# Splitting the warm-up matmuls: eight ahead of the first transposes, twelve behind the modulation, in place of 28 behind it

**Trace summary.** The page is one execution under the profiler, slowest core; times in us unless marked ns, Lnnn a source line. Parts: engine busy times, 40 slices in busy tenths (PEclk is TensorE's granted clock), DMA queues, the critical chain, the costliest instruction groups (busy, mean ns, idle before and its releaser), DMA issues.

```text
span 559.9 us, 12803 instructions; the slowest of 8 cores (553.2 to 559.9 us)
## 1 busy us (share of the span) xinstructions
PE 504.5 (90%) x4097; PEld 264.0 (47%) x4097; DVE 391.2 (70%) x605; ACT 296.2 (53%) x404; POOL 333.6 (60%) x354
## 2 busy tenths in 40 slices
PE   0149998998999999999999999999999999999991
PEld 0134465446444465446544654464545554465440
DVE  2669546765999756985688567867587755759774
ACT  2343157744656338663856565744873395225641
POOL 7000056615725876786668665875588548739677
PEclk9999998998999999999999999999999999999996
DMA  8999999399932677359633953299127904590313
GB/s 148 195 182 158 183 243 233 67 175 171 266 71 106 162 169 209 76 153 170 209 76 108 220 204 52 102 209 245 25 90 198 184 2 114 113 303 2 115 76 150
DMA packets 68192, 83.03 MB, mean 148 GB/s; under 512 B 29952, under 2 KB 52096, under 8 KB 68000
## 3 DMA queue, kind: packets, MB, share of 16 engines
q1 hardware_dynamic: 52464, 63.80, 43.6%
q0 software_dynamic: 9904, 15.66, 18.2%
q10 hardware_dynamic: 5760, 2.76, 2.6%
HBM read 65.09 MB, written 16.78 MB: 146 GB/s over the span
## 4 chain that ended last, share of the span: by engine, by line
PE 59%; DMA 8%; another core or an unknown queue 7%; ACT 6%; issue 5%; POOL 5%; SPq 4%; DVE 3%; ACTq 1%; POOLq 1%; DVEq 0%
PE pF L429 33%; PE pF L500 15%; PE pF L451 5%; PE pF L474 3%; DMA hT<-xn 3%; DMA ubuf<-wtab 2%; SPq L334 2%; DMA xin<-x 2%; POOL xin L1297 1%; PE pF L463 1%; PE pF L460 1%; ACT xn L627 1%; DMA v<-vsrc 1%; POOL fball L1297 1%
## 5 line engine op out<-in xcount | busy, mean ns | idle before, releaser
L429 PE MATMUL pF<-hT,win 128*128 128x512 bf16 x1280 | 282.2, 379 | 2.7 <-ACT hT L647 2.7
L429 PEld LDWEIGHTS pF<-hT,win 128*128 128x128 bf16 x1280 | 124.4, 98 | 151.5 <-issue 4.7
L500 PE MATMUL pF<-wout,arena 128*128 128x512 bf16 x448 | 99.4, 379 | 0.4 <-ACT arena L682 0.4
L1297 POOL TENSOR_TENSOR fball<-fball,gpbt 128x1024 f32<-128x1024 f32 x28 | 68.5, 2447 | 31.3 <-ACT fball L701 31.3
L1299 POOL TENSOR_TENSOR fball<-fball,gpbt 128x1024 f32<-128x1024 f32 x28 | 67.8, 2422 | 4.0
L500 PEld LDWEIGHTS pF<-wout,arena 128*128 128x128 bf16 x448 | 43.3, 98 | 52.1 <-issue 1.2
L1270 POOL TENSOR_TENSOR scr<-ubuf 128x527 f32<-128x527 f32 x32 | 35.0, 1093 | 47.5 <-DVE arena L951 41.4
L627 ACT ACTIVATE xn<-xin,lstat 128x1024 bf16<-128x1024 f32 x32 | 38.7, 1242 | 31.6 <-POOL lstat L1249 25.8
L1245 POOL TENSOR_SCALAR lstat<-lstat 128x1 f32<-128x1 f32 x28 | 6.2, 223 | 82.1 <-DVE lstat L892 80.6
L951 DVE SCALAR_TENSOR_TENSOR arena<-scr,ubuf 128x512 bf16<-128x512 f32 x32 | 24.2, 757 | 41.6 <-POOL scr L1270 25.7
L911 DVE SCALAR_TENSOR_TENSOR vsrc<-pF,colt,arena 128x512 bf16<-128x512 f32 x32 | 36.6, 1152 | 18.1 <-PE pF L429 17.8
(11 more groups left out here) (135 smaller groups left out, 665.6 us busy)
## 6 DMA issues: line engine op xcount, KB each, us to landing
xin<-x SPq DMA_DIRECT2D x35, 512.0 KB, 8.5
fball<-x SPq DMA_DIRECT2D x28, 512.0 KB, 5.9
y<-fball SPq DMA_DIRECT2D x28, 512.0 KB, 3.2
win<-w_in POOLq DMA_DIRECT2D x5, 1024.0 KB, 51.3
arena<-arena SPq DMA_DIRECT2D x56, 64.0 KB, 2.5
v<-vsrc ACTq DMA_DIRECT2D x32, 68.0 KB, 3.8
v<-vsrc SPq DMA_DIRECT2D x32, 68.0 KB, 4.1
wout<-w_ada POOLq DMA_DIRECT2D x4, 512.0 KB, 16.5
```

The costliest lines, as they stand in the source:

```text
L429: ins = e.matmul(bk[:], lhsT=win[:, kc, m * 128:(m + 1) * 128], rhs=hT[k % 2][:, kc, :], start=(kc == 0), stop=(kc == 7))
L500: ins = e.matmul(bk[:], lhsT=lhs, rhs=wout[:, kc, h * 512:(h + 1) * 512], start=(kc == 0), stop=(kc == 7 and not bias_by_matmul(b, i)))
L1297: chain(e.tensor_tensor(out=fb(n), in0=fb(n), in1=gpbt[:, 0:D], op=ALU.mult))
```

**Starting point.**

| | before |
|---|---|
| median of 3 runs | 561.21 us (560.72 to 563.03) |
| profiled execution | 561.41 us |
| its span, slowest core (7) | 559.9 us |
| spans of the eight cores | 553.2 to 559.9 us |
| TensorE busy (matmuls) | 504.5 us, 90% |
| VectorE, ScalarE, GpSimd busy | 391.2, 296.2, 333.6 us |
| first input projection starts, core 7 | 47.95 us |
| first 32 matmuls of it, core 7 | 7.07 us |
| idle before the first statistics, core 7 | 2.39 us |

**Reference program.**

```python
def reference(x, c, w_ada, b_ada, w_in, b_in, ..., w_out, b_out, ln_post_g, ln_post_b):
    mod = jax.nn.silu(c) @ w_ada + b_ada                  # (4, 3072)
    shift, scale, gate = jnp.split(mod, 3, axis=-1)
    h = layer_norm(x) * (1.0 + scale[:, None, :]) + shift[:, None, :]
    proj = h @ w_in + b_in                                # 1024 -> 2560: u_a, z_a, glu_b, z_b
    u_a, z_a, glu_b, z_b = proj[..., :o1], proj[..., o1:o2], proj[..., o2:o3], proj[..., o3:]
    pooled = causal_multiscale_pool(u_a)
    y_a = jnp.einsum("bsgc,gcd->bsgd", pooled, w_pool) + b_pool
    y_a = y_a.reshape(...) * ls_pool * jax.nn.silu(z_a)
    v = glu_b[..., :D_CONV] * jax.nn.sigmoid(glu_b[..., D_CONV:])
    v = causal_depthwise_conv(v, w_dw, b_dw)              # width 31
    v = jax.nn.silu(layer_norm(v) * ln_conv_g + ln_conv_b)
    y_b = (v @ w_pw + b_pw) * jax.nn.silu(z_b)
    y = jnp.concatenate([y_a, y_b], axis=-1) @ w_out + b_out
    return layer_norm(DEEPNORM_ALPHA * x + gate[:, None, :] * y) * ln_post_g + ln_post_b
```

**Modification.** Eight of the wide matmuls are placed between `mod_rows(5)` and the first transposes, twelve behind `mod_rows(7)`. The other eight are dropped. The bank is the same; it is now claimed with `take`, which has nothing to wait for, since it is the seventh of eight banks to be used.

```diff
+            wide = onesbf[:].unsqueeze(1).broadcast_to([128, 4, 128])
+
+            def keep_busy(n):
+                for i in range(n):
+                    e.matmul(warm[:].rearrange("p (a b) -> p a b", b=128), lhsT=ident[:], rhs=wide,
+                             start=True, stop=True)
+
             for kc in range(6):
                 mod_rows(kc)
+            warm = take("sig", 0, 0)
+            keep_busy(8)
             for q in range(4):
                 transposes(0, q)
             mod_rows(6)
             mod_rows(7).then_inc(S["mod"], 1)
-
-            wide = onesbf[:].unsqueeze(1).broadcast_to([128, 4, 128])
-            for n in range(28):
-                e.matmul(bank("sig", 0, 0)[:].rearrange("p (a b) -> p a b", b=128), lhsT=ident[:], rhs=wide,
-                         start=True, stop=True)
+            keep_busy(12)
 
             for j in range(4):
                 in_proj("sig", 0, j, 12 + j)
```

**After the run.** The kernel needs nearly the same time, 0.37% more.

Twenty runs of each kernel gave 563.96 us median after the change and 562.19 us before. The ratio is 1.0037 with a 95% interval of 1.0021 to 1.0052: about 2.1 us slower.

The account below looks back on a forecast made before the run. TensorE was taken to bound the kernel from its first input projection on; of 3.2 us earlier warm-ups at most 1.4 us could be had, later waits absorbing part, leaving 0.5 us less: 560.7 us, range 559.0 to 562.8 us.

Parts of the forecast that it names:

- TensorE's queue up to the modulation: Before the first projection: transposes start 1.6 us later, regain 0.9 us; warm-ups end at 44.9 us, 3.2 us earlier.
- The gate: First projection's start: its weights, queued behind the modulation's, land near 46.5 us on the slowest core; at most 1.4 us gained.
- The idle gap and the clock: Before the first projection: TensorE idles about 1.6 us until the weights land, and its clock drops to 1.2 GHz.
- the strongest way to slower: At the first projection: after idling, its first 32 matmuls lose some 3 us at 1.2 GHz; 564 us, chance 0.09.
- Later waits absorb a part: After the first projection's start: waits such as 2.4 us before the statistics absorb part of the at most 1.4 us gain.
- Core 0 gains more: Start of the first projection: core 0, whose warm-ups took 8.44 us, gains more, but its span was already 6 us shorter.

**Why the prediction was wrong.**

The prediction had the kernel 0.5 us faster, at 560.7 us and at most 562.8 us, and put 0.81 on a time within 0.5% of before. The 0.37% measured lies within that, but it is a loss, of about 2.1 us, and the 563.96 us lie above the range.

The measured cause: twelve wide matmuls behind the modulation, in place of 28, end before the weights of the first projection land. TensorE stands idle for 2.1 to 4.2 us, and on 13 of 16 profiled cores the first 32 projection matmuls then take 8.0 to 9.6 us instead of 7.07 us, at a granted clock of 0.50 for a part of them. With 28 put back behind the modulation and the eight early ones kept, the ratio to the kernel before is 0.9987 (0.9953 to 1.0021), against 1.0037 (1.0021 to 1.0052) for the change, and 16 of 16 cores run the block at full rate. Over the dies that kept their full clock (mean granted clock above 0.98 on all four cores), the slowest of four cores takes 559.2 ± 0.6 us then, and 560.7 ± 0.6 us with twelve. These figures mix chips; on the one chip where both ran, the medians of all runs were 567.43 us with 28 and 570.95 us with twelve.

Point by point:

- **TensorE's queue up to the modulation: timing nearly right, one size off.** The prediction let half of the 32 transposes run at 2.4 GHz. On core 7 all did, in 1.95 us instead of 3.57 us, and so did cores 0, 1 and 4. The copies of the transposes by ScalarE, 4.03 us, then set when VectorE could scale hT: 46.5 us on core 7 where 45.9 us was forecast. This was hidden by the weights.
- **The gate: right in kind, wrong in size.** The prediction named the weights' transfer as the next gate, and from 5.9 us for 1024 KB, measured on another core, put its landing at 46.5 us on the slowest core, which left 1.4 us to gain. It landed at 47.8 us after the change, and at 47.7 us already before it, with the projection starting at 47.95 us. The gain to be had on the slowest core was 0.2 us, and the mean start of the eight cores moved by 0.35 us. The trace of before held that landing; the estimate from other transfers was not needed.
- **The idle gap and the clock: the step that failed.** The prediction started from the premise that work ahead of the first projection counts only by how much it moves that projection's start, and so its sum of 0.5 us less has no term for the clock that the idle time costs. The start moved by 0.35 us to the earlier side, and the time rose. The lost clock stood beside the sum, as the strongest way to slower, with a gap of 1.6 us, a loss of 3 us in the first block and 564 us; slower by over 0.5% got a chance of 0.09. The gap was 3.64 us on core 7, since the weights came 1.3 us later than estimated, the eight early matmuls ran partly at 2.4 GHz, and the twelve ended at 44.4 us instead of 44.9. The loss was 8.75 - 7.07 = 1.7 us. The time was 563.96 us; about 1 us of its distance from the 560.7 us forecast is the kernel before, 562.19 us in twenty runs and 561.21 us in the three known then. That the 564 us of this way were met is luck: the loss in the block was about half of what was priced, and the kernel before was 1 us longer than known. The mechanism was written down and priced, and then left out of the sum, although the same prediction had the wide matmuls ending 1.6 us before the weights landed.
- **Later waits absorb a part: borne out for a late start at full clock, not for the loss of the clock.** With 36 wide matmuls behind the modulation, and none ahead, the first block ended 1.6 us later than before, and the slowest core of a die that kept its clock took 559.1 us, against 559.9 us before on the same chip. The chain of waits of core 7 shows a possible reason. It does not run through the first block: from 61 us it goes from SyncE's load of x, which the program holds until a later part of the projection's weights has landed, to statistics and window sums. Chain after the change (start, length, what):

```profile
61.09 0.33 SPq L286
...
61.51 10.55 DMA xin<-x
```

The kernel before issues this load at 61.50 us.

- **Core 0 gains more: not borne out.** Its projection started 3.5 us earlier, as its wide matmuls no longer ran long, and at the full clock. Its span went from 553.8 to 557.5 us in the two profiles.

What stays open: the first block ended only 0.95 us later on the mean of the cores after the change, less than the 1.6 us with 36 wide matmuls, and at the first statistics the kernel before and the changed one both stood at 88.07 us. Yet the change is slower and the kernel with 36 is not. The mean granted clock of the changed kernel on the dies that kept their clock was 0.9879, that of the kernel before 0.9898 and that of the one with 36 matmuls 0.9902; 0.0019 of 558 us is 1.1 us. By which wait a loss at 50 us reaches the end was not found: by 210 us the eight cores of the kernel before stand 6.7 us apart (statistics at 207.0 to 213.7 us), and a profile of eight cores does not resolve 1 us in that. With no wide matmuls ahead and twelve behind, the slowest core took 563.6 ± 0.6 us on the 4 dies that kept their clock, 3.9 us more than before on the same chip, although only four of eight profiled cores had a slow first block; no run explains why this is more than the loss of the change. In the profiles of the change, core 7 with its slow block had a shorter span than before (558.0 and 559.9 us). That ending the wide matmuls early costs the time is shown; that it costs it through the first block's slow matmuls is argued only.

**What to carry to other kernels.**

Filler matmuls, whose result nobody reads, must last until what the next real group waits for has landed. Read that landing from the trace of the load itself, and not from the end of the filler or from the engine that a wait is put down to. Where the landing varies (45.6 to 47.8 us over the eight cores here), err on the long side: 36 matmuls instead of 28 cost nothing that could be measured, 12 with eight more ahead of the transposes cost 0.4%.

**What the runs showed of the hardware that was not expected.**

The length of the gap alone does not decide whether the clock falls. In the changed kernel cores 0 and 1 kept 2.4 GHz after gaps of 2.88 and 3.19 us, while core 5 lost it after 2.42 us; in the second profile of the same kernel a gap of 2.08 us was followed by a block of 8.75 us. In a kernel with 8 wide matmuls ahead of the transposes and 20 behind the modulation, seven gaps of up to 1.75 us lost nothing.

The clock can fall after TensorE has started again: on core 7 of the changed kernel eight matmuls ran between 48 and 50 us at a mean granted clock of 0.76, and the stretch at 0.50 came behind them. An idle stretch that ends at full clock does not prove that the next group is safe. On core 2 the clock was down before the first matmul (0.60 from 47.0 to 47.5 us).

In the kernel before, an idle stretch of 0.34 us shortly before the 28 matmuls on core 0 went with 8.44 us for them, and on core 5 one of 0.38 us with 6.20 us. On core 0 some of the 28 took up to 634 ns each, the duration of the slow first block, where all 28 of core 5 took 379 ns at most; this, and no wait, made its projection late. The row of the granted clock does not show it: it reads 1.00 from 38 to 50 us on that core. So the level of the first matmuls is read from their durations.
